# Weight differences for the down projections: groups of 512 columns in two buffers, part of them in layer 0's query/key projection

**Profiler page.** How to read it: one execution, slowest core, us unless ns; L and a number is a source line. 1 busy time by engine, 2 the same in 40 slices (tenths; PEclk the granted TensorE clock), 3 DMA queues, 4 the chain that set the end, 5 groups by cost and what they waited for, 6 DMA issues and landing times.

```text
span 1209.2 us, 13783 instructions
## 1 busy us (share of the span) xinstructions
PE 1172.7 (97%) x5434; PEld 968.0 (80%) x5434; DVE 607.9 (50%) x783; ACT 445.0 (37%) x681; POOL 487.7 (40%) x268
## 2 busy tenths in 40 slices
PE   8999999999999799999999999999999879999998
PEld 6888887898787688888888888778887768888886
DVE  3441056243533365587456835825433525556773
ACT  5122346452221222175553324634421312225642
POOL 5536521744553444300467433033643544441004
PEclk9999999999999899999999999999999989999999
DMA  7444202257676323266663342022567652224663
GB/s 268 130 125 147 95 6 100 70 185 267 226 271 254 135 88 104 82 190 193 197 268 123 104 159 86 18 71 88 204 256 297 251 208 87 104 87 143 194 195 122
DMA packets 53085, 187.30 MB, mean 155 GB/s; under 512 B 4739, under 2 KB 4995, under 8 KB 52780
## 3 DMA queue, kind: packets, MB, share of 16 engines
q1 hardware_dynamic: 48760, 173.38, 41.4%
q10 hardware_dynamic: 4276, 13.26, 3.7%
HBM read 160.13 MB, written 26.49 MB: 154 GB/s over the span
## 4 chain that ended last, share of the span: by engine, by line
PE 82%; DMA 12%; DVE 4%; ACT 1%; issue 1%; SPq 0%; DVEq 0%; POOLq 0%; POOL 0%
PE ps L1287 25%; PE ps L1289 24%; PE ps L1288 24%; DMA w_raw<-weights 6%; DMA fold_t<-stage 5%; PE ps L1552 2%; DVE stage L983 2%; PE ps L1518 2%; PE ps L1324 1%; PE ps L1536 1%; DVE stage L982 1%; DVE prod L1003 1%; DVE prod_r L1007 1%; ACT work L657 0%; PE ps L1564 0%
## 5 line engine op out<-in xcount | busy, mean ns | idle before, releaser
L364 POOL TENSOR_TENSOR w_lo<-w_raw,w_hi 128x1024 fp32r<-128x1024 f32 (+1 forms) x179 | 446.3, 2505 | 634.2 <-ACT w_hi L490 632.7
L1287 PE MATMUL ps<-h_hi,w_hi 128*128 128x512 f32 (+1 forms) x1008 | 387.3, 384 | 25.5 <-DVE prod L1003 25.5
L490 ACT ACTIVATE w_hi<-w_raw 128x1024 fp32r<-128x1024 f32 x240 | 243.6, 1030 | 394.5 <-DMA w_raw<-weights 320.1
L1288 PE MATMUL ps<-h_lo,w_hi 128*128 128x512 f32 (+1 forms) x1008 | 384.5, 381 | 0.0
L1289 PE MATMUL ps<-h_hi,w_lo 128*128 128x512 f32 (+1 forms) x1008 | 384.5, 381 | 0.0
L1287 PEld LDWEIGHTS ps<-h_hi,w_hi 128*128 128x128 f32 x1008 | 191.2, 190 | 65.6 <-issue 29.8
L1289 PEld LDWEIGHTS ps<-h_hi,w_lo 128*128 128x128 f32 x1008 | 191.1, 190 | 36.5
L1288 PEld LDWEIGHTS ps<-h_lo,w_hi 128*128 128x128 f32 x1008 | 191.3, 190 | 35.6 <-issue 0.2
L1289 PE MATMUL ps<-w_hi,prod_r 128*128 128x512 f32 x308 | 119.8, 389 | 0.0
L1287 PE MATMUL ps<-w_hi,h_hi 128*128 128x512 f32 x288 | 115.1, 400 | 0.4 <-DVE h_lo L894 0.4
L1289 PE MATMUL ps<-w_hi,h_lo 128*128 128x512 f32 x288 | 112.3, 390 | 0.0
(11 more groups left out here) (152 smaller groups left out, 1208.0 us busy)
## 6 DMA issues: line engine op xcount, KB each, us to landing
w_raw<-weights SPq DMA_DIRECT2D x156, 512.0 KB, 3.7
stage<-fold_w SPq DMA_DIRECT2D x10, 2048.0 KB, 7.7
fold_t<-stage SPq DMA_DIRECT2D x10, 2048.0 KB, 6.6
w_raw<-fold_t SPq DMA_DIRECT2D x40, 512.0 KB, 4.2
w_raw<-fold_w SPq DMA_DIRECT2D x30, 512.0 KB, 4.2
x<-x_in SPq DMA_DIRECT2D x4, 512.0 KB, 6.2
gain_post<-norms ACTq DMA_DIRECT2D x4, 512.0 KB, 4.0
stage<-fold_w SPq DMA_DIRECT2D x2, 1024.0 KB, 5.2
```

What stands on the lines that cost most here:

```text
L364: nc.gpsimd.tensor_tensor(w_lo[:, c % RING, 0:n], w_raw[:, c % RING, 0:n], w_hi[:, c % RING, 0:n].bitcast(F32), ALU.subtract).then_inc(lo_ ...
L490: nc.scalar.activation(w_hi[:, c % RING, 0:n], w_raw[:, c % RING, 0:n], ACT.Copy).then_inc(hi_done, 1)
L1287: mm(to, held[0], moved[0], start=start, stop=False, skip_group_check=more)
L1288: mm(to, held[0], moved[1], start=False, stop=False, skip_group_check=more)
```

**Starting point.**

| what | value |
|---|---|
| median of 3 runs | 1209.98 us (1209.31 to 1210.12) |
| the profiled execution | 1211.13 us, span 1209.2 us |
| TensorE matmul busy | 1172.7 us (97%), 5434 matmuls |
| VectorE, ScalarE, GpSimd busy | 607.9, 445.0, 487.7 us |
| HBM read, written | 160.13 MB, 26.49 MB |
| chain that ended last | TensorE 82%, DMA 12%, VectorE 4% |

**Computes.**

```python
def swiglu(h, w_in, w_out):
    gu = h @ w_in
    g, u = jnp.split(gu, [FFN_HIDDEN], axis=-1)
    return (jax.nn.silu(g) * u) @ w_out

def reference(x, ...):
    for layer in range(DEPTH):          # 2
        hn = rms_norm(x, norm_mix_pre[layer])
        m = even_mixer(hn, ...) if layer % 2 == 0 else odd_mixer(hn, ...)
        x = x + rms_norm(m, norm_mix_post[layer])
        hn = rms_norm(x, norm_ffn_pre[layer])
        x = x + rms_norm(swiglu(hn, ffn_w_in[layer], ffn_w_out[layer]), norm_ffn_post[layer])
    return x
```

**Change tried.** Each layer's 5632 columns are worked in 11 groups of 512 (before: five of 1024 and one of 512). There are two buffers instead of one, each with its own semaphores for "landed" and "stored". The 22 groups of both layers are numbered through: groups 0 to 6 are made in layer 0's value and query/key projections, in memory that the retention gate and the block-sparse values take later; 7 to 14 in layer 0's gate/up projection (11 to 14 belong to layer 1's weight); 15 to 21 in layer 1's. A load is issued every 3 chunks in the first stretch and every 2.5 in the others, its store 4 chunks after it.

```diff
-FOLDS = 6
+FOLDS = 11
+FOLD_FROM = (0, 7, 15, 22)
+FOLD_BASE = (0, FIN0, FIN1)
+FOLD_EVERY = (6, 5, 5)
+def fold_phase(g):
+    return sum(g >= f for f in FOLD_FROM[1:])
+def fold_used(g, store):
+    phase = fold_phase(g)
+    return FOLD_BASE[phase] + 1 + FOLD_EVERY[phase] * (g - FOLD_FROM[phase]) // 2 + (4 if store else 0)
+def fold_moves(c):
+    used = c + 1 - RING
+    return ([(g, True) for g in range(2 * FOLDS) if fold_used(g, True) == used]
+            + [(g, False) for g in range(2 * FOLDS) if fold_used(g, False) == used])
+def folds_until(g, side):
+    return sum(i % 2 == side for i in range(g))
...
-        stage = arena("stage", [P, 4, CHUNK], 66)
+        stages = [[arena(f"stage_{phase}_{side}", [P, 4, SEQ], at + 8 * side) for side in range(2)]
+                  for phase, at in enumerate((40, 66, 66))]
...
                 sp.dma_start(w_raw[:, c % RING, 0:width(c)], source).then_inc(raw_landed[c % RING], 16)
-                for layer in range(2):
-                    j, late = divmod(c - FINS[layer] - 8, 4)
-                    for j, store in ((j - 1, True), (j, False)):
...
-                            if FOLDS * layer + j:
-                                sp.wait_ge(fold_stored, 16 * (FOLDS * layer + j))
...
+                for g, store in fold_moves(c):
+                    layer, side = g // FOLDS, g % 2
+                    part, held = slice(g % FOLDS * SEQ, (g % FOLDS + 1) * SEQ), stages[fold_phase(g)][side][:]
+                    if not store:
+                        if g >= 2:
+                            sp.wait_ge(fold_stored[side], 16 * folds_until(g, side))
+                        sp.dma_start(held, fold_w[layer].rearrange("b p k -> p b k")[:, :, part]).then_inc(fold_landed[side], 16)
+                    else:
+                        sp.wait_ge(folded, g + 1)
+                        sp.dma_start(fold_t.ap()[layer].rearrange("b p k -> p b k")[:, :, part], held).then_inc(fold_stored[side], 16)
...
             act.wait_ge(chunk_used, MV0)
+            act.wait_ge(fold_stored[1], 16 * folds_until(FOLD_FROM[1], 1))
...
             def copy_moba_v(t):
+                if t == 0:
+                    act.wait_ge(fold_stored[0], 16 * folds_until(FOLD_FROM[1], 0))
...
-            def fold(layer, j, parts):
...
+            def fold(g):
+                w11, w12, w21, w22 = (stages[fold_phase(g)][g % 2][:, i, :] for i in range(4))
+                vec.wait_ge(fold_landed[g % 2], 16 * folds_until(g + 1, g % 2))
+                own(nc.vector.tensor_tensor(w11, w12, w11, ALU.subtract))
+                own(nc.vector.tensor_tensor(w12, w22, w12, ALU.subtract))
+                own(nc.vector.tensor_tensor(w22, w22, w11, ALU.subtract))
+                nc.vector.tensor_tensor(w21, w21, w22, ALU.subtract).then_inc(folded, 1)
...
                     if p == FH:
-                        vec.wait_ge(fold_stored, 16 * FOLDS * (layer + 1))
+                        for side in range(2):
+                            vec.wait_ge(fold_stored[side], 16 * folds_until(FOLD_FROM[layer + 2], side))
...
-                        fold(layer, p // 2, (0, 1) if p == FH - 1 else (p % 2,))
+                        for g in range(FOLD_FROM[layer + 1], FOLD_FROM[layer + 2]):
+                            if 2 * p + 1 <= fold_used(g, False) + 2 - FINS[layer] <= 2 * p + 2:
+                                fold(g)
...
                 evacuate(ret_v[:, t, :], 2 * t)
+            fold(0)
             vec.wait_ge(rotary_landed, 16)
             for i in range(2 * RET):
...
+                if i % 3 == 2:
+                    fold(i // 3 + 1)
             for i in range(2 * MOBA):
...
+                if i % 3 == 0:
+                    fold(i // 3 + 3)
+            fold(6)
```

More of the change, by code:

```diff
@@ L253, in build @@
             sem(n) for n in ("silu_done", "product_done", "product_hi", "product_ready"))
-        fold_landed, folded, fold_stored, vec_lo = (
-            sem(n) for n in ("fold_landed", "folded", "fold_stored", "vec_lo"))
+        fold_landed = [sem(f"fold_landed{side}") for side in range(2)]
+        fold_stored = [sem(f"fold_stored{side}") for side in range(2)]
+        folded, vec_lo = sem("folded"), sem("vec_lo")
         sides_done, side_hi, side_ready = sem("sides_done"), sem("side_hi"), sem("side_ready")
@@ L330, in _ @@
                     if folded_t:
-                        sp.wait_ge(fold_stored, 16 * FOLDS * (layer + 1))
+                        sp.wait_ge(fold_stored[0], 16 * folds_until(FOLDS * (layer + 1), 0))
+                        sp.wait_ge(fold_stored[1], 16 * folds_until(FOLDS * (layer + 1), 1))
                     source = (fold_t.ap() if folded_t else fold_w)[layer, which][:, i * CHUNK:i * CHUNK + width(c)]
                 sp.dma_start(w_raw[:, c % RING, 0:width(c)], source).then_inc(raw_landed[c % RING], 16)
-                for layer in range(2):
-                    j, late = divmod(c - FINS[layer] - 8, 4)
-                    for j, store in ((j - 1, True), (j, False)):
[L337 to L341, removed]
-                            if FOLDS * layer + j:
-                                sp.wait_ge(fold_stored, 16 * (FOLDS * layer + j))
[L345 to L348, removed]
+                for g, store in fold_moves(c):
[8 more added lines that the diff above has]
+                        sp.dma_start(fold_t.ap()[layer].rearrange("b p k -> p b k")[:, :, part], held).then_inc(fold_stored[side], 16)
             for t in range(TILES):
```

**After the run.** Faster: a run takes 1.2% less time than it did.

| kernel | median us (lowest to highest) | against the kernel before on the same chip, 95% interval |
|---|---|---|
| before | 1210.05 (1209.31 to 1210.71) | |
| after | 1195.35 (1194.61 to 1195.86) | 0.9875 (0.986 to 0.989) |

The change gains 14.7 us, about half of the 27 us forecast, and the time lies above the range. The profiled execution after took 1195.71 us, its span is 1193.9 us.

What follows compares the result with a forecast made beforehand. The prediction took TensorE to bound the kernel: 1210 - 25.5 (waits for the product) - 3 (clock) + 1.5 (small waits left over) = about 1183 us, with 1177 to 1191 us in 8 cases of 10.

Steps and rivals of the forecast that it cites:

- The waits for the product in gate/up: Both layers' gate/up projections: TensorE's eight waits for VectorE's product, 25.5 us, would all be removed.
- p = 11: Gate/up step due after 24 chunks, waiting for the last group's store: a 7.5 us stall in each layer, should go.
- The clock would give back about 3 us: Gate/up, seven matmuls after the long stall: 2.93 us at clock 0.67, usually 1.6; two layers gain about 3 us.
- the long stall of each layer: Gate/up at p = 11: TensorE's 7.5 us wait for the last group's store in each layer, expected to go.
- TensorE has four banks of slack, so I count nothing: Layer 0's query/key projection: seven moved folds cost VectorE 19 to 46 us, but TensorE nothing.
- SyncE should hold back nothing that matters: SyncE's list: with two buffers loads wait for stores issued about 5.4 us earlier, delaying nothing that matters.
- The strongest way to the other side: Query/key projection: each of seven folds holds VectorE 9.87 us, 69 us in all; about 1243 us; slower: 0.05.

Runs made afterwards that it cites:

- four stores: The changed kernel with ScalarE's one store of bias_rows issued as four, one for each head, copies outermost: 1199.5 us, 0.9888 of the kernel before.

**Why the prediction was half right.**

**The waits for the product in gate/up would go, 25.5 us: right.** None of the eight is left. With groups of 512 columns in two buffers alone, and nothing moved to the projection of layer 0, the kernel already took 1183.2 us, with a wait of 2.1 us left at p = 11 of each layer. The reason for that stall lies in the order of issue: the last group's store goes out 5.4 us sooner, and 7.5 - 5.4 = 2.1. With the move the last store goes out sooner still, and that wait is gone too. That 1183.2 us is also the time forecast for the change is chance: this run moved no group, and its sum has other terms.

**The clock would give back about 3 us: the right mechanism, too small.** I counted only seven matmuls behind the long stall of each layer. The granted clock was also lowered after smaller waits (0.93 from 310 to 334 us, where TensorE stood 1.9 us): over layer 0's gate/up projection its mean was 0.96 before and 1.00 after, and the same 639 matmuls took 139.4 and 133.4 us. Both layers together gained 34.7 us, 9.2 more than the waits.

**"TensorE has four banks of slack, so I count nothing" for the seven folds moved to the query/key projection of layer 0: wrong, by 19.6 us, and this is the step that failed, and with it "SyncE should hold back nothing that matters", which held in gate/up only.** I read the DMA share there, 0.42 to 0.51, as room to spare, and in one sense it was the opposite: the same stretch moved 120 to 145 GB/s at that share, while gate/up moved 245 at 0.66. From 55 to 65 us nearly half of the share (21.4 of 45.6%) was one transfer, ScalarE's store of the attention's bias, which takes 57 us. The first group's store fell into it and took 39.6 us, and SyncE waited 30.6 us for it ahead of the next load; a weight chunk issued before that wait took 40.4 us to land. VectorE's work was not the trouble: it stood still for 30.5 us there, waiting for group 2. TensorE waited 6.0 us for the chunk and 8.9 us for VectorE, and the matmuls behind these waits lost about 4 us at a lower clock.

**The main cause of the outcome**, then, is two effects of opposite sign: 34.7 us gained in both gate/up projections, where the stalls behind the folds are gone, and 19.6 us lost in layer 0's projection, where the new group traffic meets the bias store. The second is shown by two runs that left the change as it is and altered only where the rows lie that the store reads. With the rows in 128 partitions the kernel took 1176.3 us, with four rows in partitions 0, 4, 8 and 12 it took 1175.7 us, against 1195.4 with them in partitions 0 to 3. In both, TensorE had no wait over 0.4 us after the start. 1195.4 - 19.6 = 1175.8. So moving seven groups to the projection is worth some 7 us (1183.2 without the move, 1175.7 with it) once the bias store is out of the way, and costs 12 us (1195.4) while it is not; the rows four apart were not tried without the move.

**Why the bias store is slow.** From partitions 0 to 3 it moved 23 GB/s on four engines and 27 GB/s on sixteen, so the number of engines did not set its pace. From four partitions that are four apart it moved 53 GB/s, still with less than a quarter of all engine time, and was over at 71 us instead of about 103. As time of a single engine the store took 172 us from partitions 0 to 3, 610 us as four stores, and 52 us both from rows four apart and from 128 partitions. The Trainium skill ("SBUF — State Buffer", section "Door 1: The DMA port swizzle") says that DMA reaches SBUF through 16 ports, that partitions 0 to 3 share one, and that 0, 4, 8 and 12 lie on four; it gives about 27 GB/s for one port, and the runs agree with 23 to 27. For four ports that makes about 109 GB/s, an estimate from the Trainium skill's figure; the run with the rows four apart showed 53, while SyncE's queue moved 274 beside it. The Trainium skill's page "DMA: Bandwidth & Descriptors" ("Rules for kernel authors") says that an outermost dimension of four confines a transfer to at most four engines; the trace agrees, with 20.8% of 16 engines. Its advice to put a larger dimension outermost did not help by itself: with the copies outermost 90.1% of the engines were held at 27 GB/s, the first group's store took 50.1 us instead of 39.6, and the kernel 1199.5 us. So here it counts where the source rows lie: with them apart, a store with four heads outermost (1175.7 us) and one with 128 partitions outermost (1176.3 us) do equally well.

**The strongest way to the other side** was that each fold holds VectorE for a landing of 9.87 us. One fold held it for 30.5 us and two more for 1.1 us together, and not because a landing is that long everywhere: the load of that group went out 30.6 us late, behind the first group's store, and then took 18.7 us. The mechanism was named, but its price came from another stretch and I gave it little weight.

That the engines with a piece of the bias store deal with it and with the group's rows in turn, and so stretch the group's store, is argued from their shares and not shown by itself. Why the store took 39.6 us and not the full time of the bias store is open.

**What to carry to other kernels.**

Read a DMA share always beside its GB/s: a share with few bytes is a transfer that holds engines, and whatever is put next to it will wait, above all a buffer's store that the issuing engine itself waits for. Before work is moved into a quiet stretch, list the other queues' transfers in it. A store that repeats a few SBUF rows many times should have those rows spread over the partitions; here that alone took the kernel from 1195.4 to 1176.3 us, while spreading the same rows over more engines gained nothing.

**What was not expected of the hardware.**

- Four SBUF rows copied 128 times each to HBM moved 23 GB/s from partitions 0 to 3 on four engines, 27 GB/s on all sixteen with the engines 90% busy. They were over in 9.6 us when they came from 128 partitions, and in some 28 us from partitions 0, 4, 8 and 12.
- Such a transfer holds up the other queue on the same engines: a 1 MB store took 39.6 us beside it with a fifth of all engine time in its hands, and 50.1 us with nine tenths. With the same bytes read from 128 partitions or from rows four apart it took 9.3 and 11.0 us.
- A fold's subtraction of 128x512 took 0.69 us or about 2.9 us; over the 22 folds of the kernel after, the median of the second subtraction was 2.88 us. SyncE waited 33.7 us for folds in that kernel, TensorE for none of them directly. Why the same instruction takes 0.69 or 2.9 us is open.
